# Products of the identity with ones, read by nobody, in TensorE's waits of the prefix stage

## What was changed

`warm(b, n)` issues `n` products of the 128x128 identity with a 128x512 tile of ones into PSUM bank `b`. Each starts its sum anew, none raises a semaphore, and nothing reads the bank before a later product starts it anew. It first awaits whatever still holds the bank. The calls stand before the first four transposed row blocks, before and behind the two decay products of the prefix, behind its keys, before row blocks 9 to 11, and behind the decay products of the core's own rows. Of the 4,417 matrix products before, none is removed.

```diff
--- before.py
+++ after.py
@@ -319,6 +319,12 @@
                     ins = pe.matmul(P[b][:, 0:n], lhsT=act_T[:, k, t0:t0 + 128], rhs=w[:, k, c0:c0 + n], start=(k == 0), stop=(k == 15))
                 ins.then_inc(S[name], up(name, *key))
 
+            def warm(b, n):
+
+                free(b)
+                for i in range(n):
+                    pe.matmul(P[b][:, 0:512], lhsT=ident[:], rhs=ones_b[:], start=True, stop=True)
+
             def rows_tr(i):
 
                 pe.wait_ge(S["xsb"], at("xsb", i))
@@ -341,6 +347,10 @@
                     ins = pe.matmul(P[br][0:16, 0:n], lhsT=rw[:, k, :], rhs=(preT if g == "p" else hT)[:, k, t0:t0 + n], start=(k == 0), stop=(k == 15))
                 ins.then_inc(S["r_mm"], up("r_mm", g, b))
                 held[br] = ("rT", g, b)
+                if g == "p":
+                    warm((br + 1) % 3, 4)
+                else:
+                    warm((br + 1) % 6, 4 if b == 0 else 8)
 
             def z(g, b):
                 t0, n = (PB if g == "p" else TB)[b]
@@ -371,8 +381,11 @@
 
 
             pe.wait_ge(S["cst"], at("cst", "ident"))
+            pe.wait_ge(S["cst"], at("cst", "ones_b"))
             for i in range(4):
+                warm(5, 24 if i == 1 else 8)
                 rows_tr(i)
+            warm(5, 6)
             pe.wait_ge(S["w_r"], at("w_r"))
             pe.wait_ge(S["cdma"], last("cdma"))
             banks(0, 1, 2)
@@ -385,13 +398,16 @@
                 rows_tr(4 + c)
             rows_tr(7)
             banks(0, 1, 2)
+            warm(0, 8)
             decay("p", 1)
             z("p", 1)
             for c in range(3):
                 keys("p", 1, c, wk)
+            warm(0, 14)
             rows_tr(8)
             banks(3, 4, 5, 0, 1, 2)
             for c in range(3):
+                warm(0, 8)
                 rows_tr(9 + c)
                 free(f"T{c % 2}")
                 pe.wait_ge(S["kout"], at("kout", "p", 1, c))
```

## What the kernel has to compute

```python
h = rmsnorm(x, norm_w)
proj = h @ w_in
a_u, a_v, a_g, b_q, b_k, b_v, b_r, b_g, x_q, x_g = jnp.split(proj, split_points(), axis=-1)
log_a = jax.nn.log_sigmoid((b_r @ b_wa + b_ba).astype(jnp.float32)) / GATE_TAU
...
cum = jnp.cumsum(log_a..., axis=2)
k_out = kc * jnp.exp(cum[:, :, -1:] - cum)
decay = jnp.exp(cum[:, :, -1])
...
s = dec[..., None] * s + jnp.einsum('bjhd,bjhe->bhde', k_o, v_i)
```

## Where the time went without the edit

| | |
|---|---|
| time, median of 3 runs | 810.03 us (809.38 to 810.87) |
| profiled execution | 809.01 us |
| its span on the slowest core | 807.9 us (fastest core 792.0 us) |
| TensorE busy | 691.6 us, 86% of the span |
| VectorE, ScalarE, GpSimd busy | 292.0, 218.0, 221.5 us |
| mean granted clock of TensorE, slowest core | 0.940 of full speed |
| chain that ended last | PE 64%, DMA 15%, ACT 7%, issue 5%, DVE 5%, POOL 4% |

### Profiler output for the unedited kernel

The page is one execution under the profiler, slowest core; times in us unless marked ns, Lnnn a source line. Parts: engine busy times, 40 slices in busy tenths (PEclk is TensorE's granted clock), DMA queues, the critical chain, the costliest instruction groups (busy, mean ns, idle before and its releaser), DMA issues.

```text
span 807.9 us, 12230 instructions; the slowest of 8 cores (792.0 to 807.9 us)
## 1 busy us (share of the span) xinstructions
PE 691.6 (86%) x4417; PEld 404.6 (50%) x4417; DVE 292.0 (36%) x513; ACT 218.0 (27%) x451; POOL 221.5 (27%) x290
## 2 busy tenths in 40 slices
PE   0567769799999999999976797695989999999995
PEld 0323246456766567555544464463656554444442
DVE  0543646674100203325241231342343455342434
ACT  3051644352012212110121323212962121101012
POOL 7141253211000203644534362533222110000001
PEclk9988859999999999999997898897999999999998
DMA  9843080795440598994977368779931961352522
GB/s 208 177 161 143 4 273 37 92 189 62 88 67 1 84 169 143 163 158 128 167 150 97 40 77 118 107 118 121 167 53 38 226 109 73 110 202 105 208 105 105
DMA packets 81901, 97.77 MB, mean 121 GB/s; under 512 B 4641, under 2 KB 75826, under 8 KB 77106
## 3 DMA queue, kind: packets, MB, share of 16 engines
q0 software_dynamic: 60272, 44.11, 41.0%
q1 hardware_dynamic: 21570, 52.87, 19.7%
HBM read 125.18 MB, written 15.89 MB: 175 GB/s over the span
## 4 chain that ended last, share of the span: by engine, by line
PE 64%; DMA 15%; ACT 7%; issue 5%; DVE 5%; POOL 4%; SPq 0%; DVEq 0%; ACTq 0%; POOLq 0%
PE P L313 22%; PE P L684 15%; PE P L319 12%; DMA ss<-S0f 8%; PE P L407 3%; DMA xf<-xpre 2%; PE P L341 2%; PE T L330 2%; DMA ck<-ckT 1%; DMA cv<-cv 1%; ACT junk L710 1%; POOL Sb L1393 1%; PE P L432 1%; ACT L754 1%; PE P L667 1%
## 5 line engine op out<-in xcount | busy, mean ns | idle before, releaser
L313 PE MATMUL P<-hT,W 128*128 128x384 bf16 x1536 | 271.2, 336 | 0.8 <-DVE branchT L1137 0.7
L313 PEld LDWEIGHTS P<-hT,W 128*128 128x128 bf16 x1536 | 154.0, 101 | 103.3 <-issue 14.8
L684 PE MATMUL P<-wo,branchT 128*128 128x512 bf16 x576 | 124.6, 379 | 0.0
L319 PE MATMUL P<-W,hT 128*128 128x384 bf16 x576 | 95.1, 326 | 0.0
L684 PEld LDWEIGHTS P<-wo,branchT 128*128 128x128 bf16 x576 | 56.3, 98 | 67.5
L319 PEld LDWEIGHTS P<-W,hT 128*128 128x128 bf16 x576 | 56.1, 98 | 36.3
L754 ACT ACTIVATE branchT<-P 128x384 bf16<-128x384 f32 x48 | 23.0, 491 | 123.9 <-PE P L313 123.8
L1223 DVE TENSOR_TENSOR ysl<-P,xres 128x512 f32<-128x512 f32 x36 | 24.9, 691 | 74.8 <-PE P L684 74.8
L330 PE MATMUL T<-ident,x_tok 128*128 128x128 bf16 x128 | 13.0, 274 | 33.8 <-POOL x_tok L1278 24.4
L914 ACT ACTIVATE xres<-ysl 128x2048 f32<-128x2048 f32 x8 | 15.3, 1910 | 95.3 <-DVE ysl L1223 95.3
L1265 POOL TENSOR_SCALAR nms<-nss 128x1 f32<-128x1 f32 x19 | 3.7, 194 | 129.0 <-ACT junk L710 80.8
(11 more groups left out here) (184 smaller groups left out, 851.7 us busy)
## 6 DMA issues: line engine op xcount, KB each, us to landing
W<-w_in POOLq DMA_DIRECT2D x14, 1536.0 KB, 17.4
xf<-xpre SPq DMA_DIRECT2D x8, 1024.0 KB, 9.5
xf<-xp SPq DMA_DIRECT2D x8, 1024.0 KB, 6.2
wo<-w_out POOLq DMA_DIRECT2D x4, 2048.0 KB, 31.2
xres<-xp SPq DMA_DIRECT2D x8, 1024.0 KB, 5.0
yp<-ysl SPq DMA_DIRECT2D x8, 1024.0 KB, 4.2
S0f<-s SPq DMA_DIRECT2D x16, 288.0 KB, 6.4
ss<-S0f SPq DMA_DIRECT2D x16, 288.0 KB, 4.3
```

The costliest lines, as they stand in the source:

```text
L313: ins = pe.matmul(P[b][0:m, 0:n], lhsT=w[:, k, c0:c0 + m], rhs=act_T[:, k, t0:t0 + n], start=(k == 0), stop=(k == 15))
L319: ins = pe.matmul(P[b][:, 0:n], lhsT=act_T[:, k, t0:t0 + 128], rhs=w[:, k, c0:c0 + n], start=(k == 0), stop=(k == 15))
L684: ins = pe.matmul(P[b][:, 0:512], lhsT=branchT[:, k, t * 128:(t + 1) * 128], rhs=wo[q][:, k, :], start=(k == 0), stop=(k == 15))
```

## Timing with the edit

The kernel now needs 1.0% less time.

With the change the kernel takes 801.69 us (median of 4 runs, 800.59 to 802.91) against 809.81 us before: a ratio of 0.9898, 95% interval 0.9877 to 0.9919. A second comparison of the same two kernels gave 802.61 against 810.32 us, a ratio of 0.9906 (0.9872 to 0.9939). A ratio is taken without the executions that a lower clock on one die slowed, and it need not equal the quotient of the medians given beside it. The predicted 803.0 us and the forecast of faster held.

A forecast was written before the change was run, and what follows sets the result against it. It took TensorE's waits in the prefix's stage, and the halved clock after them, as the limit. Gains of 2.3, 2.6, 1.8 and 0.8 made 7.5 us, less 0.5 us for overruns: 803.0 us, between 799.0 and 808.5.

The forecast's parts named there:

- The first decay: The prefix's first decay products: with the clock kept up they end 5.54 - 3.62 = 1.9 us earlier, passed on through ScalarE.
- its transposes: Transposes ahead of the prefix's first decay products: with them the gain there rises from 1.9 to some 2.3 us.
- The second decay: The prefix's second decay products, on the chain: at the quick rate they give 6.26 - 3.62 = 2.6 us.
- The first products of M: M's first 24 products: they give 5.82 - 4.06 = 1.8 us, the transposes ahead of them little.
- eight added products before row block 11: Filling ahead of M: some 1.7 us standing in row block 11's way, so the transposes there give little.
- the strongest way to the other side: Clock stays low in short fillings; eight products, 3.1 us, overrun waits, rows some 5 us later: 815 us; slower's chance 0.11.
- The keys of the core's own rows: Start of the key products for the core's own rows: it may give 0.8 us.
- overrun waits: Deduction of 0.5 us from the summed gain for added products that last longer than the wait they fill.

## Afterwards

### Why the prediction was right

**The main cause.** The change speeds up the two decay products of the prefix by keeping TensorE's clock up in the waits ahead of them. On the mean of eight cores they fell from 5.5 and 5.9 us to 3.6 us each; on core 3 the granted clock in the second one was 0.50 before and is 1.00 after. The row blocks and keys behind them moved up with them: row block 8, the first row block behind the second decay, follows the first decay's start 4.3 us earlier. With the added products cut to 8 columns, in the same places, the decays took 5.8 and 6.0 us and the kernel 807.45 us, a ratio to the kernel before of 0.9985 (0.9956 to 1.0015). With only the products up to the one group behind the second decay it took 802.61 us, a ratio of 0.9934 (0.9909 to 0.9959), and 4.2 of the full change's 6.4 us were left at the end of the prefix's work; with only those after it 807.83 us, a ratio of 0.9992 (0.9955 to 1.0029), and 0.2 us. So it is the work of the added products, not their place or their waits, that pays, and about two thirds of the stage's gain is that of the products around the two decays. The rest of it comes from the later products, and only with the earlier ones in place; whether that rest lasts to the end is not shown, since the full change and its parts ran in different comparisons. The Trainium skill says on its page "TensorE: Matmul & The Clock Gate" (section "What's actually happening") that the array's default is the lower of two rates, 1.2 and 2.4 GHz, and that activity releases it. The trace agrees: sixteen 512-column products took 6.26 us at the lower rate after a wait and 3.62 us with the wait filled.

**The first decay** was given 1.9 us, and its transposes 0.4 us more. The 1.9 us came, and 1.8 us of it passed on through ScalarE's order to row block 4, which follows the decay's start after 17.5 in place of 19.3 us. The 0.4 us did not: the decay starts no earlier (35.14 against 35.15 us on core 3; on the mean 33.3 us before, 33.9 us after and 33.5 us in a second execution). On core 3 the chain up to it runs through the loads of its row blocks.

**The second decay** was given 2.6 us and measured 2.3 us on the mean. On seven of eight cores it had been slow before, with 6.1 to 6.4 us; on core 5 it took 3.61 us already. With row block 8 coming 4.3 us earlier after the first decay's start, the two decays carry as the prediction said.

**The first products of M**, the matrix of keys against tokens, were given 1.8 us, with little lost ahead of them. This step failed: they gained 0.8 us (5.1 to 4.3), and the way from row block 8 to M grew by 0.8 us (17.9 to 18.7). The prediction saw that eight added products before row block 11 would stand in the way for 1.7 us (1.8 us by its own figures) and took that for about even. On core 3 they ran at a granted clock of 0.50, took 3.62 us and came onto the chain. Without the groups before row blocks 9 to 11 that way takes 17.0 us and M's first products 6.0 us, and the kernel 802.01 us: in the stage, gain and cost balance. This is also where the strongest way to the other side, that the clock does not rise in short fillings and these overrun the waits, came true in part: on cores 3 and 5 the way took 21.5 and 21.4 us, and M's first products were slow even so (5.5 and 5.7 us). The prediction priced this way with eight products before each of row blocks 1 and 8 to 11; before row block 1 there are 24, before row block 8 fourteen.

**The keys of the core's own rows** were given 0.8 us. From their start to the state's products, which close the prefix's work, it took 48.3 us before and 47.2 us after: some 1.0 us, so this term was about right. **The decay products of the core's own rows**, just ahead of these keys, were given nothing, although the change adds products behind each of them. Their stretch fell from 21.1 to 20.1 us: another 1.0 us. The third of them took 4.05 to 4.98 us on seven of eight cores before and takes 2.77 us on seven of eight after. Together that is 2.1 us from the end of M's first 24 products to the state's products (91.0 to 88.9).

**The sum** was 7.0 us: 4.9 for the decays, 1.8 for M's first products and 0.8 for the keys, less 0.5 for overrun waits. The stage gave 6.4 us from the first decay's start: 4.3 at row block 8, nothing between there and the end of M's first products, 2.1 behind. So the decays' terms were 0.6 us and M's 1.8 us too large, what comes behind M was 1.3 us too small, and the 0.5 us taken off makes up the rest: the sum came near in part because errors cancel. The stage's gain does last: the mean of the cores' spans fell by 6.4 us (801.3 to 794.9) in the second comparison. The time fell by 8.1 us and then by 7.7 us. In the second comparison the slowest core came 1.2 us nearer to the mean one (7.6 to 6.3 us above it); why, the runs don't show. The stage's 6.4 us alone would have given an estimated 803.4 us (809.81 - 6.4), so this extra took the time away from 803.0 us and not towards it.

### What to carry to other kernels

Where the same product takes nearly twice as long after a wait, fill the waits ahead of products on the chain with wide work that nobody reads; 8 columns did nothing, 512 did. Count what a filler costs at the low clock: where it stands between two short transposes on the chain, it takes back what it gives. Test such groups one by one and together: here one part carried two thirds of the gain by itself, and another brought nothing alone but the rest beside it.

### What was not expected

The wait just ahead of a product does not decide the clock alone. With only the products around the first decay, the second decay took 3.61 us on core 3 and 6.48 us on core 1 of one execution, after the same idle 1.76 us. It was slow on just the four cores whose first sixteen products of the keys had been quick (3.63 us, against 4.88 to 5.31 us on the other four). What links the two is not shown.

The granted clock of the profile can read 1.00 early in a trace where products run at the low rate: with 8-column products it stands at 1.00 from 30 to 40 us on core 1, where the first decay took 5.49 us. The lengths of equal products showed the rate there.

The cores of one execution differ by far more than the change is worth: 792.0 to 807.9 us before, 787.2 to 801.6 us after, and core 1 had 795.3 us before and 801.6 us after.
